# A hybrid decoder layer on eight cores: the weight stream stored partition by partition in HBM

## The chip, the cores and the metric

The kernel runs on all 8 cores of one Trainium2 chip, each core with its own copy of the inputs and its own 32 of the 256 tokens. There is no exchange between cores. The metric is the device time of the slowest core in microseconds (us).

## What is computed

One decoder layer over 256 positions of width 2048, everything in float32. Cut to what matters here:

```python
def reference(x, mem, ...):
    x = layer_norm(ALPHA * x + hybrid_mixer(x, w_in, ...), ...)       # sparse attention and latent attention, gated, projected
    x = layer_norm(ALPHA * x + memory_attention(x, mem, ...), ...)    # 4 heads into 256 memory tokens
    x = layer_norm(ALPHA * x + peer_ffn(x, w_query, keys, u, v), ...) # 16 experts for each of 8 heads, by product keys
```

The first two sub-layers and the query projection of the third read every dense weight once, 194 MB as they are packed here. The third then reads, for each token, 128 rows of `expert_u` and 128 of `expert_v` that are only known once the scores are there:

```python
act = gelu(einsum('chkd,cd->chk', expert_u[e_c], x_c))
out = einsum('chk,chkd->cd', g_c * act, expert_v[e_c])
```

## The kernel before

All dense weights are cut into **units** of 128 partitions x 2048 floats (1 MB, 8 KB for each partition). `STREAM` lists them in the order in which TensorE uses them: 185 units (`WEIGHT_UNITS`). `weight_stream` packs them into one array, `stream`, before the launch. On the chip SyncE (SP) reads that array from its beginning to its end in the loop from L467 on, and puts each unit into a place in SBUF: 10 places of a ring, 6 that it takes over from other tiles as these fall free, and two more (`ring_flat`, `ring_mid`), 18 in all. `slots_of_units` plans, before anything runs, which unit goes where (`SLOT`), which unit must have been used before (`FREE_AFTER`), and how many neighbouring units one DMA brings (`WIDTH`: 1, 2 or 4, so 1, 2 or 4 MB). By that plan 13 DMAs bring one unit, 42 bring two and 22 bring four: 77 DMAs, 185 units.

Ahead of each DMA SP waits until its place is free (`wait_slot_free`, on the semaphore `used`, which TensorE raises after each unit); TensorE waits for the landing of each (`landed`, on `unit_in`). The matmuls on the units are the helpers `quick_unit` (L536, with the core's own 32 tokens), `turned_unit` (L571) and `plain_unit` (L584, both with all 256 tokens or the memory), `hidden_unit` (L558), and the first unit's loop at L709. After the last unit GpSimd gathers the experts' rows with 34 indirect DMAs (L1361) into the same places: 30 of 128 rows of 16 KB (a `u` row and its `v` row side by side in `peer_uv`), and 4 of 128 rows of 8 KB. VectorE multiplies each by the token (L1304), TensorE sums the `v` rows (L873), and after the last the norm and the store of the output end the kernel (L1315 to L1328, L482).

What the change touches is the place of a unit's 128 rows in HBM. Before, the rows of one DMA stand one behind the other: a DMA of `n` units reads one unbroken block of `n` MB, 128 rows of `n` x 8 KB, row `p` for partition `p`:

```python
rows = a["stream"][u * P * UNIT:(u + WIDTH[u]) * P * UNIT].rearrange("(p c) -> p c", p=P)
sp.dma_start(place_of_all(u), rows).then_inc(unit_in[SLOT[u]], 16)
```

For that `weight_stream` turns the units that one DMA brings (its last lines).

Of the kernel before, what the change touches and what calls it, by code (L numbers as in the profile page):

```python
# [26 lines left out]
P = 128  # L27
# [26 lines left out]
UNIT = 2048  # L54
# [44 lines left out]
WEIGHT_UNITS = len(STREAM)  # L99
# [46 lines left out]
def slots_of_units():  # L146

    freed = {k: k - SLOTS for k in range(SLOTS)}
    slots, before, width = [], [], {}
    events = {start for start, _, _ in CLOSED}  # L150
    u = 0
    while u < UNITS_ALL:
        for start, group, until in CLOSED:
            for k in group if u == start else ():
                if until is None:
                    del freed[k]
                else:
                    freed[k] = until
        slot = min(freed, key=freed.get)
        taken = (slot,)  # L160
        for group in TOUCHING:
            n = len(group)
            patience = n if n == 2 else 7
            if (len(taken) == 1 and slot in group and 2 <= u and u + n <= WEIGHT_UNITS and not events & set(range(u + 1, u + n))
                    and (n == 2 or QUADS_FROM <= u < QUADS_TO)
                    and all(k in freed and freed[k] <= max(freed[slot] + patience, -1) for k in group)):
                taken = group
        if u in HELD and len(HELD[u][0]) == 2:
            taken = min((group for group in TOUCHING if len(group) == 2 and all(k in freed for k in group)),
                        key=lambda group: max(freed[k] for k in group))  # L170
        width[u] = len(taken)
        for k in taken:
            slots.append(k)
            before.append(max(freed[j] for j in taken))
        for k in taken:
            freed[k] = u
            u += 1
    return slots, before, width


SLOT, FREE_AFTER, WIDTH = slots_of_units()
# [60 lines left out]
def layer_kernel(nc, a, out):  # L242
    ctx = ExitStack()
    with ctx:
# [12 lines left out]
        def sem(name):  # L257
            return ctx.enter_context(nc.semaphore(name))

        (ring,), (_, x_all, mem_t, x_own, q_t, qn_t, o_nsa, o_mla, merge_nsa, bias) = overlay(  # L260
            "ring", (RING + 6) * UNIT, [("ring", [P, RING + 6, UNIT], F32)],
            [("ring_only", [P, RING, UNIT], F32), ("x_all", [P, KD, T], F32), ("mem_t", [P, KD, T], F32)]
# [94 lines left out]
        unit_in = [sem(f"unit_in{k}") for k in range(SLOTS)]  # L357
# [63 lines left out]
        def place(unit):  # L421

            return slots[SLOT[unit]]

        def place_of_all(unit):

            n = WIDTH[unit]
            return place(unit) if n == 1 else ring[:, SLOT[unit]:SLOT[unit] + n, :].rearrange("p k c -> p (k c)")

        def wait_slot_free(eng, unit):  # L430

            last = FREE_AFTER[unit]
            if last < 0:
                return
            if last < WEIGHT_UNITS:
                eng.wait_ge(used, last + 1)
            elif HELD[last][0] == "u":
                eng.wait_ge(dotted, HELD[last][1] + 1)
            else:
                eng.wait_ge(used, WEIGHT_UNITS + HELD[last][1] + 1)  # L440
# [21 lines left out]
        @block.sync  # L462
        def _(sp):

            sp.dma_start(x_all[:, :, :], a["x_all"]).then_inc(x_in, 16)
            sp.dma_start(x_own[:, :, :], a["x_own"]).then_inc(own_in, 16)
            for u in range(WEIGHT_UNITS):  # L467
                if u == MEM_FROM:

                    sp.wait_ge(used, max(n for n in range(u) if SLOT[n] in SLOT_MEM) + 1)  # L470
                    sp.dma_start(mem_t[:, :, :], a["mem_t"]).then_inc(mem_in, 16)
                if u in WIDTH:
                    wait_slot_free(sp, u)
                if u not in WIDTH:
                    continue
                rows = a["stream"][u * P * UNIT:(u + WIDTH[u]) * P * UNIT].rearrange("(p c) -> p c", p=P)
                sp.dma_start(place_of_all(u), rows).then_inc(unit_in[SLOT[u]], 16)
                if u == 0:
                    for dst, src in const_loads:
                        sp.dma_start(dst, src).then_inc(const_in, 16)  # L480
            sp.wait_ge(normed, 1)
            sp.dma_start(out, res3[:, :]).then_inc(stored, 16)  # L482
            sp.wait_ge(stored, 16)
# [530 lines left out]
        def _(dve):  # L1014
# [222 lines left out]
            def sixteen(lists):  # L1237

                for v, _, s in lists:
                    ins = dve.max(v[:, 0:8], s)  # L1240
                chain.link(ins)
                for v, at, s in lists:
                    ins = dve.max_index(at[:, 0:8], v[:, 0:8], s)
                chain.link(ins)
                for v, _, s in lists:
                    ins = dve.match_replace(s, v[:, 0:8], s, -3e38)
                chain.link(ins)
                for v, _, s in lists:
                    ins = dve.max(v[:, 8:16], s)
                chain.link(ins)  # L1250
                for v, at, s in lists:
                    ins = dve.max_index(at[:, 8:16], v[:, 8:16], s)
                chain.link(ins)
# [116 lines left out]
def units_of(w, slices):  # L1370

    k, n = w.shape
    return w.reshape(k // (slices * P), slices, P, n).transpose(0, 2, 1, 3).reshape(-1, P, UNIT)


def weight_stream(i):
    w_in = i["w_in"][0]
    off_kv, off_gate = D, D + 6 * 2 * HD
    off_mla_q = off_gate + 3 * HEADS
    off_mla_kv = off_mla_q + HEADS * (NOPE + ROPE)  # L1380
    off_merge = off_mla_kv + KV_RANK + ROPE
    mla_q = w_in[:, off_mla_q:off_mla_kv].reshape(D, HEADS, NOPE + ROPE)
    kv = [w_in[:, off_kv + 256 * k:off_kv + 256 * (k + 1)] for k in range(6)]
    gate_cols = w_in[:, off_gate:off_mla_q].reshape(D, 3, STEPS, GRP).transpose(0, 3, 2, 1).reshape(D, 3 * HEADS)
    small = np.concatenate([w_in[:, off_mla_kv + KV_RANK:off_merge], gate_cols,
                            np.zeros((D, P - ROPE - 3 * HEADS), np.float32)], 1)
    parts = {"small": units_of(small, KD), "cmp": units_of(np.concatenate([kv[0], kv[1]], 1), 4),
             "ks": units_of(np.concatenate([kv[2], kv[4]], 1), 4), "vs": units_of(np.concatenate([kv[3], kv[5]], 1), 4),
             "w1k": units_of(i["cmp_k_w1"][0], 8), "w1v": units_of(i["cmp_v_w1"][0], 8),
             "ckv": units_of(w_in[:, off_mla_kv:off_mla_kv + KV_RANK], 4),  # L1390
             "r0": units_of(mla_q[:, :, NOPE:NOPE + HALF].reshape(D, -1), 4),
             "r1": units_of(mla_q[:, :, NOPE + HALF:].reshape(D, -1), 4),
             "mk": units_of(i["mem_w_k"][0], 4), "mv": units_of(i["mem_w_v"][0], 4), "mq": units_of(i["mem_w_q"][0], 4)}
    columns = {"q": w_in[:, 0:D], "n": mla_q[:, :, 0:NOPE].reshape(D, -1), "a": w_in[:, off_merge:off_merge + D],
               "b": w_in[:, off_merge + D:off_merge + 2 * D], "nb": i["w_branch_nsa"][0], "mb": i["w_branch_mla"][0],
               "mix": i["w_mix_out"][0], "mo": i["mem_w_o"][0], "pq": i["peer_w_query"][0]}
    for name, w in columns.items():
        for c in range(4):
            parts[f"{name}{c}"] = units_of(w[:, 512 * c:512 * (c + 1)], 4)
    uk = i["mla_w_uk"][0].reshape(KV_RANK, STEPS, GRP, NOPE).transpose(1, 3, 2, 0).reshape(STEPS, 1, P, UNIT)  # L1400
    uv = i["mla_w_uv"][0].reshape(4, P, STEPS, 512).transpose(2, 1, 0, 3).reshape(STEPS, 1, P, UNIT)
    for s in range(STEPS):
        parts[f"uk{s}"], parts[f"uv{s}"] = uk[s], uv[s]
    units = np.stack([parts[n][m] for n, m in STREAM])
    for u in WIDTH:
        n = WIDTH[u]
        if u < WEIGHT_UNITS and n > 1:
            units[u:u + n] = units[u:u + n].transpose(1, 0, 2).reshape(n, P, UNIT)
    return units.reshape(-1)


def shared_arrays(i):
# [40 lines left out]
```

## Time and profile before

| what | value |
|---|---|
| time, median of 3 runs | 827.89 us (806.39 to 839.28) |
| time of the profiled execution | 811.69 us |
| its span on the slowest core (core 6) | 809.3 us |
| its spans on all cores | 805.2 to 809.3 us |
| busy: PE, DVE, ACT, POOL | 521.7, 209.0, 62.5, 52.5 us |
| moved by the DMA engines | 267.63 MB, mean 331 GB/s |

The span runs from the first to the last instruction of a core. PE is TensorE's matmuls, PEld its weight loads, DVE VectorE, ACT ScalarE, POOL GpSimd, SP SyncE; SPq is SP as it issues DMAs. A row of windows gives, for a stretch of the span, the busy time of each engine with its instructions, the granted TensorE clock as a share of full speed, the mean busy share of the 16 DMA engines, and what they moved.

### The profile page before, as it was taken

Reading aid. Unit: us, or ns where it says so; the run is one execution under the profiler, and the core shown is the slowest. Engines: PE = TensorE matmul, PEld = TensorE weight load, DVE = VectorE, ACT = ScalarE, POOL = GpSimd, SP = SyncE. Lnnn points to the kernel's source line nnn. Section 1 sums busy time; section 2 is a strip of 40 time slices with the busy share of each in tenths; the row PEclk is TensorE's granted clock in tenths of the full one; section 3 lists DMA queues with packets and bytes.
Section 4 is the critical chain, followed back from the end, with each engine's and each line's share of the span. In section 5 each row is a group of like instructions: output and inputs, shape, how many; then the busy total and the mean of one; then the engine's idle time right before and its main releaser. Section 6 shows DMA issues by size and latency. Waiting matters only on the chain.

```text
span 809.3 us, 7378 instructions; the slowest of 8 cores (805.2 to 809.3 us)
## 1 busy us (share of the span) xinstructions
PE 521.7 (64%) x3160; PEld 233.3 (29%) x3160; DVE 209.0 (26%) x499; ACT 62.5 (8%) x166; POOL 52.5 (6%) x50
## 2 busy tenths in 40 slices
PE   0999999789784767569939554486765343323323
PEld 0876753333341322226603111123322000000000
DVE  0101000220230101010100110044584964344445
ACT  0000000210320011010000000011112100000001
POOL 1010000001000000000000000000030351111300
PEclk9999999999998778798978777699855555555555
DMA  8999999999999999999999999999999999999993
GB/s 251 336 333 334 335 339 328 342 330 349 332 341 336 344 329 346 347 342 335 339 341 343 336 341 337 336 340 334 336 343 335 342 340 340 345 336 341 339 336 118
DMA packets 18287, 267.63 MB, mean 331 GB/s; under 512 B 2742, under 2 KB 3227, under 8 KB 3792
## 3 DMA queue, kind: packets, MB, share of 16 engines
q1 hardware_dynamic: 12384, 199.15, 72.8%
q0 software_dynamic: 5296, 67.84, 24.6%
q8 instruction: 25, 0.41, 0.2%
q10 hardware_dynamic: 576, 0.18, 0.1%
q14 instruction: 6, 0.05, 0.0%
HBM read 266.88 MB, written 0.28 MB: 330 GB/s over the span
## 4 chain that ended last, share of the span: by engine, by line
DMA 55%; PE 35%; DVE 6%; ACT 2%; another core or an unknown queue 1%; issue 1%; POOL 0%; SPq 0%; POOLq 0%; DVEq 0%; ACTq 0%
DMA t_ring<-stream 39%; DMA t_ring<-peer_uv,t_experts 11%; PE big L571 10%; PE acc L536 9%; PE big L584 9%; DMA t_ring<-peer_uv,t_last_rows 5%; DVE t_ring L1304 3%; PE big L709 2%; PE big L873 1%; PE acc L558 1%; PE fold L525 1%; PE att L603 1%; DVE t_diag L1310 1%; PE big L632 0%
## 5 line engine op out<-in xcount | busy, mean ns | idle before, releaser
L873 PE MATMUL big<-t_ring,t_diag 128*32 128x512 f32 x256 | 61.9, 1060 | 114.6 <-DVE t_diag L1310 98.5
L536 PE MATMUL acc<-t_ring,t_x_own 128*32 128x512 f32 x528 | 78.3, 687 | 44.2 <-DMA t_ring<-stream 44.2
L1304 DVE CUSTOM_DVE_ANT_0 t_ring<-t_ring,t_x_rep 128x2048 f32<-128x2048 f32 x32 | 73.3, 2290 | 71.2 <-DMA t_ring<-peer_uv,t_experts 70.5
L1031 DVE STREAM_TRANSPOSE t_partial<-acc 128x512 f32<-128x512 f32 (+1 forms) x37 | 25.9, 700 | 202.3 <-PE acc L536 181.8
L1361 POOL DMA_INDIRECT t_ring<-peer_uv,t_experts x30 | 38.1, 1270 | 520.6 <-PE acc L536 423.5
L571 PE MATMUL big<-t_x_all,t_ring 128*128 128x256 f32 x256 | 58.9, 389 | 0.0
L873 PEld LDWEIGHTS big<-t_ring,t_diag 128*32 128x32 f32 x256 | 6.5, 140 | 169.8 <-DVE t_diag L1310 148.8
L571 PEld LDWEIGHTS big<-t_x_all,t_ring 128*128 128x128 f32 x256 | 49.1, 194 | 11.1 <-issue 4.5
L584 PE MATMUL big<-t_ring,t_x_all 128*128 128x512 f32 x112 | 49.9, 599 | 0.0
L536 PE MATMUL acc<-t_ring,t_x_t 128*32 128x512 f32 x160 | 26.0, 790 | 16.3 <-DMA t_ring<-stream 14.3
L536 PE MATMUL acc<-t_ring,t_y_sum 128*32 128x512 f32 x128 | 21.1, 790 | 23.5 <-DMA t_ring<-stream 22.5
L536 PEld LDWEIGHTS acc<-t_ring,t_x_own 128*32 128x32 f32 x528 | 13.7, 116 | 69.9 <-issue 35.5
L536 PE MATMUL acc<-t_ring,t_o_mla 128*32 128x512 f32 x128 | 20.5, 787 | 16.4 <-DMA t_ring<-stream 16.4
L571 PE MATMUL big<-t_mem_t,t_ring 128*128 128x256 f32 x128 | 29.7, 392 | 0.5 <-DMA t_ring<-stream 0.5
L584 PE MATMUL big<-t_ring,t_mem_t 128*128 128x512 f32 x64 | 29.8, 615 | 0.0
L584 PEld LDWEIGHTS big<-t_ring,t_x_all 128*128 128x128 f32 x112 | 20.7, 190 | 29.3 <-issue 29.3
L571 PEld LDWEIGHTS big<-t_mem_t,t_ring 128*128 128x128 f32 x128 | 24.9, 198 | 6.5 <-issue 1.7
L536 PE MATMUL acc<-t_ring,t_o_nsa 128*32 128x512 f32 x128 | 17.7, 675 | 13.9 <-DMA t_ring<-stream 13.9
L709 PE MATMUL big<-t_ring,t_x_all 128*128 128x64 f32 x64 | 13.9, 422 | 18.3 <-DMA t_ring<-stream 18.3
L709 PEld LDWEIGHTS big<-t_ring,t_x_all 128*128 128x128 f32 x64 | 13.7, 332 | 18.3 <-DMA t_ring<-stream 18.3
L1009 ACT ACTIVATE t_gelu<-t_dots 128x1 f32<-128x1 f32 x32 | 6.5, 203 | 162.0 <-DVE t_dots L1304 162.0
L525 PE MATMUL fold<-t_partial,t_fold_m 128*32 128x128 f32 (+1 forms) x296 | 16.4, 294 | 4.0 <-DVE t_partial L1031 4.0
(245 smaller groups left out, 419.7 us busy)
## 6 DMA issues: line engine op xcount, KB each, us to landing
t_ring<-stream SPq DMA_DIRECT2D x22, 4096.0 KB, 31.4
t_ring<-stream SPq DMA_DIRECT2D x42, 2048.0 KB, 31.4
t_ring<-stream SPq DMA_DIRECT2D x5, 1024.0 KB, 27.3
t_ring_mid<-stream SPq DMA_DIRECT2D x4, 1024.0 KB, 30.4
t_ring_flat<-stream SPq DMA_DIRECT2D x4, 1024.0 KB, 32.6
t_x_all<-x_all SPq DMA_DIRECT2D x1, 2048.0 KB, 11.2
t_mem_t<-mem_t SPq DMA_DIRECT2D x1, 2048.0 KB, 19.8
t_bias<-bias_rows POOLq DMA_DIRECT2D x4, 128.0 KB, 11.4
```

The lines of the kernel that those rows point to most:

```text
L525: mm = pe.matmul(dst[i * TOK:(i + 1) * TOK, 0:blocks * TOK], fold_m[:, :], turned[:, :, i, :], start=True, stop=True)
L536: mm = pe.matmul(acc[lit(name) % 2][j * TOK:(j + 1) * TOK, :], tokens[:, GRP * m + j, :], w[:, j * 512:(j + 1) * 512], start=m == 0, stop= ...
L558: mm = pe.matmul(acc[lit(name) % 2][j * TOK:(j + 1) * TOK, 0:CMP_HID], flat[:, kv, pos, :], w[:, i * CMP_HID:(i + 1) * CMP_HID], start=pos ...
L571: mm = pe.matmul(big[b // 2][:, b % 2 * T:(b % 2 + 1) * T], w[:, j * 512 + b * P:j * 512 + (b + 1) * P], x[:, k, :], start=k == 0 and b % ...
L584: mm = pe.matmul(big[t][:, :], x[:, k, t * P:(t + 1) * P], w[:, j * 512:(j + 1) * 512], start=k == 0, stop=k == KD - 1)
L603: mm = pe.transpose(dst[:, b * P:(b + 1) * P], src[:, b * P:(b + 1) * P], ident[:, :])
L709: mm = pe.matmul(big[0][:, t * ROPE:(t + 1) * ROPE], x_all[:, k, t * P:(t + 1) * P], w[:, k * P:k * P + ROPE], start=k == 0, stop=k == KD - 1)
L873: mm = pe.matmul(big[1][q * TOK:(q + 1) * TOK, :], diag[:, pair % 2, j, :], rows[:, q * 512:(q + 1) * 512], start=pair + j == 0, stop=pair ...
L1031: dve.transpose(partial[:, n % 2, 0:cols], acc[n % 2][:, 0:cols]).then_inc(acc_taken[n % 2], 1)
L1304: dve.tensor_tensor_reduce(rows, rows, x2_rep[:, :], 1.0, 0.0, ALU.mult, ALU.add, dots[:, pair, j:j + 1]).then_inc(dotted, 1)
L1310: dve.tensor_scalar(diag[:, pair % 2, j, :], fold_m[:, :], gelu8[:, pair, j:j + 1], gate8[:, pair, j:j + 1], ALU.mult, ALU.mult).then_inc( ...
L1361: pool.indirect_dma_start(to, None, table, bass.IndirectOffsetOnAxis(ap=index, axis=0)).then_inc(rows_in[SLOT[unit]], 16)
```

## The change

The array `stream` becomes a matrix of 128 rows, one for each partition, and 185 x 2048 floats in a row: first partition 0's part of every unit, then partition 1's, and so on. A row is 185 x 8 KB, 1,515,520 bytes. DMA `u` reads columns `u` x 2048 on, of all 128 rows: 128 pieces of 8, 16 or 32 KB that lie 1,515,520 bytes apart, each beginning where the piece of the DMA ahead of it ended. Places, widths, waits, order and the number of DMAs are as before; the bytes that land in SBUF are the same. On each engine the instructions and their order are the same as before, under line numbers lower by one behind L476.

```diff
@@ layer_kernel, SP's loop
                 if u not in WIDTH:
                     continue
-                rows = a["stream"][u * P * UNIT:(u + WIDTH[u]) * P * UNIT].rearrange("(p c) -> p c", p=P)
-                sp.dma_start(place_of_all(u), rows).then_inc(unit_in[SLOT[u]], 16)
+                sp.dma_start(place_of_all(u), a["stream"][:, u * UNIT:(u + WIDTH[u]) * UNIT]).then_inc(unit_in[SLOT[u]], 16)
@@ weight_stream
     units = np.stack([parts[n][m] for n, m in STREAM])
-    for u in WIDTH:
-        n = WIDTH[u]
-        if u < WEIGHT_UNITS and n > 1:
-            units[u:u + n] = units[u:u + n].transpose(1, 0, 2).reshape(n, P, UNIT)
-    return units.reshape(-1)
+    return units.transpose(1, 0, 2).reshape(P, -1)
```

## Rows read from the trace of the kernel before

**Rows 1.** The page: span, and busy tenths, clock and DMA in 40 equal slices.

```profile
span 809.3 us, 7378 instructions; the slowest of 8 cores (805.2 to 809.3 us)
...
PE   0999999789784767569939554486765343323323
...
PEclk9999999999998778798978777699855555555555
DMA  8999999999999999999999999999999999999993
GB/s 251 336 333 334 335 339 328 342 330 349 332 341 336 344 329 346 347 342 335 339 341 343 336 341 337 336 340 334 336 343 335 342 340 340 345 336 341 339 336 118
```

**Rows 2.** Windows of the slowest core: start, stream, gathers, end (columns in its first line).

```profile
core 6: us, PE busy (x) PEld busy (x) DVE busy (x) ACT busy (x) POOL busy (x), PEclk, DMA share, GB/s
...
3.00:20.00 17.00, 1.66 (x8) 1.66 (x9) 0.43 (x1) 1.28 (x1) 0.00 (x0) 1.00 0.95 278
20.00:210.00 190.00, 183.29 (x1006) 107.61 (x1005) 21.30 (x67) 15.25 (x40) 5.66 (x10) 0.98 1.00 336
210.00:600.00 390.00, 259.05 (x1781) 111.44 (x1784) 79.38 (x232) 31.52 (x77) 5.93 (x6) 0.83 1.00 339
600.00:795.00 195.00, 73.08 (x356) 11.52 (x348) 101.71 (x187) 12.74 (x46) 38.71 (x28) 0.51 0.99 338
...
800.00:809.30 9.30, 2.70 (x12) 0.79 (x12) 3.71 (x10) 0.20 (x1) 0.00 (x0) 0.68 0.07 28
```

**Rows 3.** The chain of waits in shares of the span.

```profile
DMA 55%; PE 35%; DVE 6%; ACT 2%; another core or an unknown queue 1%; issue 1%; POOL 0%; SPq 0%; POOLq 0%; DVEq 0%; ACTq 0%
DMA t_ring<-stream 39%; DMA t_ring<-peer_uv,t_experts 11%; PE big L571 10%; PE acc L536 9%; PE big L584 9%; DMA t_ring<-peer_uv,t_last_rows 5%; DVE t_ring L1304 3%; PE big L709 2%; PE big L873 1%; PE acc L558 1%; PE fold L525 1%; PE att L603 1%; DVE t_diag L1310 1%; PE big L632 0%
```

**Rows 4.** The tile `stream`: issues, one waiter (us, times), issue to landing.

```profile
L477 SPq DMA_DIRECT2D t_ring<-stream x69: 327/328/2364, 1.7 to 559.5; - x69
...
  PE acc L536: 111.3, 22
...
DMA to landing us min/median/max: 16.6/31.4/54.5
```

**Rows 5.** What SP's own queue waited for: us in total, times, longest.

```profile
SPq L477 <- PE acc L536: 331.1, 47, 19.4
...
SPq L477 <- PE big L571: 66.0, 5, 27.0
SPq L477 <- PE big L584: 49.4, 4, 24.7
```

**Rows 6.** DMA issues: number, KB each, median us to landing.

```profile
t_ring<-stream SPq DMA_DIRECT2D x22, 4096.0 KB, 31.4
t_ring<-stream SPq DMA_DIRECT2D x42, 2048.0 KB, 31.4
t_ring<-stream SPq DMA_DIRECT2D x5, 1024.0 KB, 27.3
t_ring_mid<-stream SPq DMA_DIRECT2D x4, 1024.0 KB, 30.4
t_ring_flat<-stream SPq DMA_DIRECT2D x4, 1024.0 KB, 32.6
```

**Rows 7.** DMA packets of the core, and the two large queues.

```profile
DMA packets 18287, 267.63 MB, mean 331 GB/s; under 512 B 2742, under 2 KB 3227, under 8 KB 3792
...
q1 hardware_dynamic: 12384, 199.15, 72.8%
q0 software_dynamic: 5296, 67.84, 24.6%
```

**Rows 8.** The chain in order of time, two pieces at its end.

```profile
758.38 41.48 DMA t_ring<-peer_uv,t_last_rows
...
805.95 0.75 DVE t_res L1328
```

## The prediction

> **What bounds the kernel now.** I read the slices of the page first. The DMA row stands at 9 in every slice but the first and the last, and the row below it between 328 and 349 GB/s, whatever PE, VectorE and the clock do in the same slice [rows 1]. So the 16 DMA engines never run dry. The windows say the same in three numbers: 336 GB/s from 20 to 210 us, 339 from 210 to 600, 338 from 600 to 795, at a DMA share of 0.99 to 1.00 [rows 2]. The first two windows hold the weight stream (its last DMA is issued at 559.5 us and lands some 40 us later [rows 4]), the third the gathers.
>
> Then the chain: 55% of the span is DMA, 39% the stream and 16% the gathers, and 35% is PE [rows 3]. PE's share lies mostly in the first 210 us, where PE is busy 183.29 of 190 us [rows 2]. There PE and the DMA engines are both full. From 210 us on PE is busy 259.05 of 390 us and waits for landings, 111.3 us of them at L536 alone [rows 4].
>
> SP is never late. Its queue waits 331.1 + 66.0 + 49.4 = 446.5 us for free places in front of stream DMAs [rows 5], while a DMA takes 31.4 us from issue to landing [rows 4, 6], in which 31.4 x 338 GB/s = 10.6 MB pass: at any time some 10 MB, three or more DMAs, are queued ahead of the newest.
>
> So the time is bytes by rate. 267.63 MB [rows 7] at 338 GB/s are 791.8 us; the rest of the 809.3 us is the slower start (278 GB/s from 3 to 20 us) and the end, in which almost nothing is moved (28 GB/s from 800 us on [rows 2], the last gather landing at 758.38 + 41.48 = 799.9 us and the output written behind it [rows 8]).
>
> **The change part by part.** *Instructions.* None is added, removed or moved, and no semaphore's meaning changes. The 77 issues cost SP 328 ns each, 25 us in all [rows 4]. Should the new address pattern make an issue dearer, even the longest one seen, 2364 ns, taken for all would add 77 x 2.0 = 157 us to an SP that has 446.5 us of waiting, and the 31.4 us of queued work behind each issue hide the delay of one. Cost: 0.
>
> *Packets.* A row of a DMA was an unbroken piece of 8, 16 or 32 KB and still is. The 77 DMAs have 9856 rows; queue q1 counts 12384 packets in 199.15 MB with all the small loads [rows 7], so a row is about one packet, and I expect the same count.
>
> *Where the rows lie.* This is the change. The stream's bytes are 185 units of 1,048,576 B, 193.99 MB, and at the 338 GB/s of its windows they take 573.9 us. Everything hangs on the rate at which the engines read pieces that are 1.5 MB apart and not neighbours. Each per cent of it is 5.7 us, 0.7% of the time; the DMA engines being full, a loss shows in whole.
>
> The trace has no strided stream, but it has the nearest thing: the gathers read 128 rows of 16 KB from wherever the experts lie in a table of 268 MB. These scattered rows come at 338 GB/s between 600 and 795 us, against 336 and 339 for the unbroken blocks [rows 2]. By the queues' rows it is the same: q0 moved 67.84 MB in 24.6% of the engines' span, 67.84 / (0.246 x 809.3) = 340.8 GB/s, q1 199.15 MB in 72.8%, 338.0 GB/s [rows 7]. Going by that pair, scattering the rows costs between +1.7 us (338 for 339) and -4.7 us (340.8 for 338.0, over 573.9 us).
>
> A second comparison lies inside the stream. Before, the distance between rows is the row's own length: 8 KB in 13 DMAs, 16 in 42, 32 in 22 [rows 6]. The narrow ones fill the first 210 us, the wide ones most of what follows, and the rates are 336 and 339 [rows 2]. Distance and length together move the rate by 0.9%.
>
> The far bounds: the lowest full slice of the stream is 328 GB/s, the highest 349 [rows 1]. At 328 the stream takes 591.4 us (+17.5), at 349 555.8 (-18.1). The start gives a still lower rate, 278 GB/s [rows 2], with small packets among the large (2742 of the core's 18287 are under 512 B [rows 7]); at that rate the stream would take 697.8 us (+124). I hold that as the outer end and do not weigh it, since every row here stays 8 KB or longer. A gain isn't kept whole: in the first 210 us PE is busy 96% of the time, so a faster stream would only wait for places there. Of -18.1 us the part behind 210 us counts, 390 of 580, -12.2 us.
>
> I take 0, the value of the nearest row, the gathers.
>
> A rule of the Trainium skill speaks against this: "DMA: Bandwidth & Descriptors", section "Latency and other measured facts", says that copies of 128 rows of 16 KB slow down when rows lie a large power of two apart: 207 GB/s each way at 512 KiB, 164 at 2 MiB, where a pitch with 4 KiB added to a power of two ran in full, 214. An estimate by that page for a pitch between these two would be 573.9 x (214/207 - 1) = +19 us to 573.9 x (214/164 - 1) = +175 us; but the same entry has the padded pitch in full, and 1,515,520 B is 185 times 8 KiB, an odd multiple, so by its last clause nothing is lost. No row of this trace has such a pitch.
>
> **Sum.** 811.69 us (the profiled execution, span 809.3) + 0 = 811.7 us, between -12 and +18. The three timed runs are 806.39, 827.89 and 839.28, so their median stands 2.0% above the profiled execution, and unchanged means both 811.7 and 827.9. As the time I give the middle, 820.
>
> **The rivals.** *A: the pitch gets in its own way (slower).* All rows of a DMA begin at one distance, and the 16 engines walk them together, so unlike in the gathers the same clash, once there, would return in every DMA; and two cores that share memory do it at once. For it: the gathers' rows are spread by chance, so they don't exclude a pattern that is bad by its regularity. Against it: regular distances of 8, 16 and 32 KB ran at 336 to 339 [rows 2, 6], and the new one, an odd multiple of 8 KB, is less regular than these. Price at the lowest slice's rate, 328: +17.5 us, 829.2 on the profile's scale, +2.2%. It decides from 573.9 x 338 / (573.9 + 16.2) = 328.7 GB/s on; above that it stays within 2%. This is also the place of the page's rule above. Chance 0.15.
>
> *B: the unbroken block was the brake (faster).* Before, the engines of a core crowd into 1 to 4 MB; spread over 194 MB they might disturb each other less. For it: q0's 340.8 over q1's 338.0. Against it: the windows of gathers are no faster than those of the stream [rows 2]. Even at 349 GB/s it is -12.2 us, 799.5 or -1.5%, because PE fills the first 210 us; to pass -2% the stream would need some 353 GB/s (573.9 x (1 - 338 / 353) x 390 / 580 = 16.4 us), which no slice shows. Chance of a true gain over 2%: 0.09. Below that it belongs to my forecast.
>
> *C: the change is not what it says.* If the new pattern were cut into smaller pieces, packets would rise above 12384 and the rate would fall towards the start's 278 GB/s: 811.7 + 124 = 936 us. The last dimension is unbroken on both sides, so I give it 0.02.
>
> **How the numbers follow.** Forecast, no change worth 2%: 0.74; A 0.15, B 0.09, C 0.02. A measurement of this kernel can tell about 2% from no change. The range holds the forecast on both scales: from 806.39 with a few us of gain, 803, to 827.89 + 17.5 = 845. That leaves out the large forms of A, C and of B. Faster 0.09, same 0.74, slower 0.17.
>
> **What would show it.** Right: GB/s of 334 to 342 in the windows of 20 to 210 and 210 to 600 us, 12384 packets in q1, a median of about 31 us to landing for the stream's DMAs, SP still waiting over 400 us for places, and the gathers unchanged at 338. Wrong: a stream rate below 329 with gathers at 338 (A), a rate above 350 and PE on the chain beyond 210 us (B), or more packets (C).

## The result, and the profile after

The changed kernel takes 802.06 us (median of 15 runs), the kernel before 806.79 us (15 runs, with the three shown ahead of the prediction among them). Some executions of either kernel take 3 to 5% longer than the rest, and the ratios leave these out. The ratio is 0.9943, with a 95% interval of 0.9927 to 0.996: about 4.6 us faster, well inside 2%, but clear of zero. The profiled execution took 802.91 us. I had said 820 us, 803 to 845, no change. The small gain was not forecast, and the time lies a microsecond below the range.

The page of the changed kernel, in the same lines as [rows 1] and [rows 7]:

```profile
span 800.5 us, 7378 instructions; the slowest of 8 cores (794.7 to 800.5 us)
...
DMA  8999999999899999999999999999999999999993
GB/s 268 345 337 336 342 334 342 350 342 339 288 315 341 339 345 351 344 343 345 343 348 342 346 350 338 345 345 346 342 340 350 343 346 341 347 339 350 343 342 142
DMA packets 18287, 267.63 MB, mean 334 GB/s; under 512 B 2742, under 2 KB 3227, under 8 KB 3792
...
q1 hardware_dynamic: 12384, 199.15, 72.2%
q0 software_dynamic: 5296, 67.84, 24.6%
```

The packets are the same to the last one, so the change does what it says and nothing was cut up. The rates are higher than in [rows 1] in most slices, but two of them, 10 and 11 (200 to 240 us), have fallen to 288 and 315, and at the first of them the DMA row shows an 8. The windows, with the columns of [rows 2]:

```profile
20.00:210.00 190.00, 183.28 (x997) 107.24 (x997) 20.59 (x66) 14.25 (x40) 5.65 (x10) 0.97 0.97 334
210.00:600.00 390.00, 266.13 (x1816) 114.32 (x1816) 86.34 (x263) 33.31 (x80) 6.67 (x7) 0.83 0.99 343
...
660.00:720.00 60.00, 19.35 (x80) 2.02 (x80) 24.39 (x29) 1.93 (x10) 9.36 (x10) 0.50 1.00 343
```

Behind 210 us the stream runs at 343 GB/s instead of 339 [rows 2]. Ahead of it the DMA share is 0.97 and the rate 334 against 336: on this core, the slowest, the engines ran dry for a while. These two traces come from different executions and perhaps different chips; their spans differ by 8.8 us, twice what the timed comparison gives. So the rows of one chip, below, carry the reading, not these.

SP waits as before and the landings come sooner than in [rows 4, 6]:

```profile
SPq L476 <- PE acc L535: 326.2, 47, 18.7
```

```profile
t_ring<-stream SPq DMA_DIRECT2D x22, 4096.0 KB, 30.4
t_ring<-stream SPq DMA_DIRECT2D x42, 2048.0 KB, 28.2
```

### The profile page after: what moved, and what is told of

It reads as the page before. It is cut to its first block, busy times and chain, and to the rows that moved or that the text cites. A ratio compares the mean times of both kernels' runs of the same rounds, so it can differ in the third digit from the quotient of the medians.

```text
span 800.5 us, 7378 instructions; the slowest of 8 cores (794.7 to 800.5 us)
## 1 busy us (share of the span) xinstructions
PE 523.0 (65%) x3160; PEld 235.2 (29%) x3160; DVE 209.4 (26%) x499; ACT 62.5 (8%) x166; POOL 51.2 (6%) x50
## 4 chain that ended last, share of the span: by engine, by line
DMA 56%; PE 38%; DVE 3%; ACT 2%; issue 1%; POOL 0%; SPq 0%; POOLq 0%; DVEq 0%; ACTq 0%
DMA t_ring<-stream 35%; DMA t_ring<-peer_uv,t_experts 16%; PE big L570 11%; PE acc L535 9%; PE big L583 9%; DMA t_ring<-peer_uv,t_last_rows 5%; PE big L708 2%; PE big L872 1%; PE acc L557 1%; DVE t_ring L1303 1%; PE big L631 1%; PE fold L524 1%; PE att L602 1%; ACT t_probs L908 1%; PE att L654 0%
## 5 line engine op out<-in xcount | busy, mean ns | idle before, releaser
L535 PE MATMUL acc<-t_ring,t_x_t 128*32 128x512 f32 x160 | 23.6, 725 | 13.2 <-DMA t_ring<-stream 11.2
L535 PE MATMUL acc<-t_ring,t_o_mla 128*32 128x512 f32 x128 | 18.3, 711 | 17.9 <-DMA t_ring<-stream 17.9
L583 PEld LDWEIGHTS big<-t_ring,t_x_all 128*128 128x128 f32 x112 | 20.7, 190 | 29.3 <-issue 29.3
L524 PEld LDWEIGHTS fold<-t_partial,t_fold_m 128*32 128x32 f32 x296 | 8.8, 121 | 34.7 <-DVE t_partial L1030 17.9
```

Source lines behind the costliest of these rows:

```text
L524: mm = pe.matmul(dst[i * TOK:(i + 1) * TOK, 0:blocks * TOK], fold_m[:, :], turned[:, :, i, :], start=True, stop=True)
L535: mm = pe.matmul(acc[lit(name) % 2][j * TOK:(j + 1) * TOK, :], tokens[:, GRP * m + j, :], w[:, j * 512:(j + 1) * 512], start=m == 0, stop= ...
L583: mm = pe.matmul(big[t][:, :], x[:, k, t * P:(t + 1) * P], w[:, j * 512:(j + 1) * 512], start=k == 0, stop=k == KD - 1)
```

## The experiments

Two kinds of kernel were run: the whole kernel with another layout of the stream, and the stream alone. Chips differ, as will be seen, so only what ran on one chip is compared. There were five sets: e1 to e4, e5 to e8, e9 to e12, e13 to e16, e17 and e18, each on a chip of its own.

### The change again, and two other layouts (e1 to e4)

**e1**: the changed kernel as it is.

> The changed kernel as it is, beside the kernel before on one chip, as the yardstick for its neighbours. All theories: ratio 0.994, within 0.992 to 0.996. Windows from 210 to 580 us at 341 to 344 GB/s where the kernel before had 338 to 340, and a DMA share under 1.00 between 20 and 210 us. If the gathers (660 to 770 us) again run above the 339 to 343 GB/s of before, part of the difference between the two traces isn't the stream's layout.

Measured: ratio 1.001 (0.9994 to 1.0026). On this chip the kernel before needs 811 to 814 us, and the change gives nothing. The gathers ran at 338 to 340 GB/s on all eight cores, and the stream behind 210 us at 337 to 339. All theories had missed.

**e2**: blocks as before, each row followed by 4 KB that nobody reads. Against the kernel before, cut to SP's loop (`weight_stream` lays the rows out to match):

```diff
-                rows = a["stream"][u * P * UNIT:(u + WIDTH[u]) * P * UNIT].rearrange("(p c) -> p c", p=P)
+                at, pitch = ROW_OF[u]      # pitch = WIDTH[u] * UNIT + 1024
+                rows = a["stream"][at:at + P * pitch].rearrange("(p c) -> p c", p=P)[:, 0:WIDTH[u] * UNIT]
```

> Blocks as before, one for each DMA, but each row is followed by 4 KB that nobody reads: rows 12, 20 or 36 KB apart instead of 8, 16 or 32. Theory 'round distances' (the gain comes from rows that no longer lie a power of two apart): ratio 0.994, as the changed kernel. Theory 'spread' (the gain comes from 128 rows that lie over 194 MB and not in 1 to 4 MB): ratio 1.000, since the blocks stay small. Theory 'continuation' (each partition's reads go on where the last stopped): 1.000.

Measured: 0.9966 (0.9946 to 0.9986). A little faster where the matrix wasn't. No theory had this: it is short of the 0.994 of "round distances", and more than the 1.000 of the other two.

**e3**: the matrix, with the DMAs' columns in a mixed order.

```diff
-                sp.dma_start(place_of_all(u), a["stream"][:, u * UNIT:(u + WIDTH[u]) * UNIT]).then_inc(unit_in[SLOT[u]], 16)
+                sp.dma_start(place_of_all(u), a["stream"][:, AT[u] * UNIT:(AT[u] + WIDTH[u]) * UNIT]).then_inc(unit_in[SLOT[u]], 16)
```

> The matrix of the changed kernel, but the 77 DMAs' columns stand in a mixed order along each row (DMA i takes place i*31 mod 77), so that no DMA goes on where the one ahead stopped. Theory 'continuation': ratio 1.000. Theories 'spread' and 'round distances': 0.994, as the distances between the rows of a DMA are unchanged.

Measured: 1.0007 (0.999 to 1.0025), the same as e1. On this chip it makes no difference whether a DMA goes on where the last one stopped; but as e1 had no gain here, this could not show whether a gain survives the mixing. It decides nothing about "continuation".

**e4**: the matrix with rows of 256 units, of which 185 are filled. Against the changed kernel:

```diff
-    return units.transpose(1, 0, 2).reshape(P, -1)
+    rows = np.zeros((P, 256 * UNIT), np.float32)
+    rows[:, 0:WEIGHT_UNITS * UNIT] = units.transpose(1, 0, 2).reshape(P, -1)
+    return rows
```

> The matrix with rows of 256 units, of which 185 are read: rows exactly 2 MiB apart. My rival A (a regular distance gets in its own way), which did not decide at 185 units, should decide here if a round distance is what it needs: by the estimate from the Trainium skill (DMA: Bandwidth & Descriptors, Latency and other measured facts) the stream at 164/214 of its rate costs 175 us, ratio about 1.2. Theory 'spread' alone, without any harm from round distances: 0.994.

Measured: 1.6891 (1.6762 to 1.702), a median of 1378.85 us. My estimate of about 1.2 was far too small. From the page of e4, queue q1 and the rate by slices, and its windows:

```profile
GB/s 165 160 158 181 162 155 163 137 152 164 138 166 194 154 183 194 166 206 170 169 157 168 169 157 171 168 157 180 197 172 168 182 188 288 334 246 341 338 343 236
...
q1 hardware_dynamic: 12384, 199.15, 82.2%
```

```profile
20.00:210.00 190.00, 118.70 (x610) 83.30 (x610) 7.49 (x18) 4.85 (x11) 2.96 (x5) 0.80 0.98 162
210.00:580.00 370.00, 181.51 (x813) 71.60 (x813) 30.36 (x107) 23.57 (x66) 2.70 (x5) 0.69 1.00 164
```

Same packets, same bytes, DMA share 0.98 and 1.00, and half the rate, until the gathers at the end are back at 341. That is how a bad distance looks: the engines show as full, and only the GB/s tell that each packet takes twice as long. From the chain's side it is PE that waits, 473.6 us for the stream in place of 111.3 [rows 4]:

```profile
PE acc L535 <- DMA t_ring<-stream: 473.6, 46, 24.2
```

### The stream alone (e5 to e8, e12, e16 to e18)

SP issues the same 77 DMAs into the same 18 places and waits only until what a place held has landed. All computation of the layer, all other loads and the gathers are left out; the output is zeros.

> The stream alone, in blocks as before: the same 77 DMAs into the same 18 places, SP waiting only for the landing of what a place held before; no other load, no gathers and no computation of the layer, and zeros as output. This is the pure price of the layout. At the 338 GB/s of the windows the 193.99 MB take 573.9 us, so 575 to 585 us with start and end. It is the yardstick for the three below.

> The stream alone from the matrix of the changed kernel, all else as in e5. Theory 'layout pays' (scattering the rows raises the memory's rate, and the first chip's 0.994 came from that): at least 1% below e5, 6 us, since nothing else binds here. Theory 'no layout effect' (a distance of 185 units is as good as blocks, and 0.994 is of one chip or of where the arrays came to lie): within 0.5% of e5.

> The stream alone from padded blocks (rows 12, 20 or 36 KB apart). Theory 'round distances cost a little even in blocks' (e2 gave 0.9966): 0.5 to 1% below e5. Theory 'no layout effect': within 0.5% of e5.

> The stream alone from rows of 256 units and 4 KB, so 2 MiB and 4 KB apart, all else as in e5. At exactly 2 MiB the stream ran at 162 to 174 GB/s in e4. If the round distance alone is the harm, 4 KB more restore the rate: within 2% of e6. If it is the width of the span (256 MB in place of 194) or the distance as such, it stays near 170 GB/s, some 1140 us.

> The stream alone from rows of 192 units, so 1,572,864 bytes apart (3 x 512 KiB), seven units more than the changed kernel's 185; compare with e6. Rival A in its milder form: if what harms is a distance that is a multiple of a large power of two, this one, a multiple of 512 KiB, is clearly slower than e6 though it is nearly as long; between e6's 576 us and the 2 MiB rate's 1140 us. If only exact powers of two harm, it stays within 1% of e6.

> The stream alone from rows of 193 units (193 x 8 KiB apart). If e12's 633 us against e6's 576 came from the distance being a multiple of 512 KiB, this odd multiple of 8 KiB is back within 1% of 576 us; if it came from rows longer than what is read, it stays near 620.

> The stream alone in blocks, as e5, for e18 on the same chip. 574 to 581 us.

> The stream alone from the matrix, as e6. Theory 'the layout's whole gain is in the transfers themselves': 4 to 5 us below e17, as in the whole kernel on the chip of e14. Theory 'the transfers alone gain less, and the rest comes about beside the kernel's own pauses and other traffic': 2 us below e17 again. If the kernel before takes 811 us or more on this chip and e18 equals e17, the chip decides.

| run | distance of the rows | median us | all runs us |
|---|---|---|---|
| e5 | blocks: 8, 16, 32 KB | 578.54 | 577.46 to 579.92 |
| e6, chip of e5 | matrix, 185 x 8 KiB | 576.33 | 576.09 to 577.51 |
| e7, chip of e5 | padded blocks: 12, 20, 36 KB | 577.22 | 576.21 to 577.47 |
| e8, chip of e5 | matrix, 2 MiB and 4 KB | 603.72 | 601.97 to 605.71 |
| e12 | matrix, 192 x 8 KiB = 3 x 512 KiB | 633.00 | 620.18 to 657.59 |
| e16 | matrix, 193 x 8 KiB | 579.84 | 578.46 to 580.54 |
| e17 | blocks | 578.50 | 577.78 to 578.85 |
| e18, chip of e17 | matrix, 185 x 8 KiB | 577.32 | 575.63 to 580.21 |

Of the expectations, those of e5, e16 and e17 held. The matrix and the padded blocks alone gained 0.4% and 0.2% (e6, e7), where "layout pays" and "round distances" asked for 1% and 0.5%; both lie within the 0.5% of "no layout effect". In e8 neither theory had the size: 4.8% over e6, not at most 2% and not 1140 us. In e12 rival A's milder form came true. In e18 the gain was 1.2 us, nearer to the 2 us of the second theory than to the 4 or 5 of the first.

A distance that isn't bad and one that is, by one window each (e16, then e12):

```profile
210.00:560.00 350.00, 0.00 (x0) 0.00 (x0) 1.00 1.00 342
```

```profile
210.00:560.00 350.00, 0.00 (x0) 0.00 (x0) 1.00 1.00 319
```

A matrix of 192 units takes 8 to 14% longer than e6 over its four runs, one of 193 units 0.6%, though its rows are longer. These are three chips, but chips differ by 1%, not by 8. So it is the distance, and not the length of the row or the parts that aren't read. 192 x 8 KiB is a multiple of 512 KiB; whether a smaller power of two would do the same harm was not tried. At 2 MiB half the rate is gone (e4), and 4 KB more give most of it back, to 4.8% above e6.

The matrix of 185 units beats the blocks by 2.2 us in one pair and 1.2 us in the other. The effect is small and of one sign, but the runs overlap in the second pair and just touch in the first. This is less than the 5 us of the whole kernel.

### Does a busy PE cost part of the gain? (e9 to e11)

**e9** is the changed kernel; **e10** and **e11** are the kernel before and the changed kernel with slices 1 and 2 of 4 left out of every heavy unit.

```diff
@@ turned_unit
-                for j in range(4):
+                for j in (0, 3):
                     k = 4 * m + j
@@ plain_unit
-                for j in slices:
+                for j in [j for j in slices if j in (0, 3)]:
```

> The changed kernel once more, since the chip of e1 to e4 gave 1.001 where the first comparison gave 0.994, and the stream alone gains 0.4% from the matrix (e6 against e5, 2.2 us, 0.27% of the whole). Theory 'small layout effect, and the rest is the chip': between 0.994 and 1.001, and 0.997 if the stream's 2.2 us come through in whole. Theory 'a true 0.57% that one chip hides': 0.994 or lower where the kernel before runs at 804 to 807 us.

> The kernel before, with half of the slices of the heavy units (all 256 tokens or the memory) left out: two of four slices, so part of each of these products is missing. PE no longer fills the first 210 us. If the DMA engines alone set the time there, it stays within 0.3% of the kernel before (1.000): nothing of PE's 183 us was on the path. If PE held the stream back, it is faster. It is the yardstick for e11.

> The changed kernel with the same slices left out. My prediction said that of a faster stream the part in the first 210 us is lost to a busy PE. If so, e11 against e10 gains more than e9 against the kernel before, by about half as much again (580/390). If e11 to e10 is the same ratio as e9, PE's load costs no part of the gain.

Measured against the kernel before: e9 0.9952 (0.9935 to 0.997), e10 0.9953 (0.994 to 0.9966), e11 0.9925 (0.9903 to 0.9948). So the gain is back on this chip. e9 fits "small layout effect", and its interval just reaches the 0.994 of "a true 0.57%" too. Taking half of the heavy matmuls away alone gives as much as the change, more than the 0.3% that DMA engines as the only limit allowed: PE does hold the stream back in part. With them away the change gives 0.9925 / 0.9953 = 0.9972, 2.3 us, which is what the stream alone gave. My expectation, half as much again as e9, fell: the gain became smaller, if anything.

The windows of e10 and of e11, 20 to 210 and 210 to 580 us, each on its slowest core:

```profile
20.00:210.00 190.00, 157.24 (x823) 81.75 (x822) 25.16 (x85) 18.52 (x49) 5.67 (x10) 0.78 1.00 340
210.00:580.00 370.00, 247.70 (x1610) 97.88 (x1610) 66.75 (x177) 26.51 (x63) 0.65 (x1) 0.74 1.00 344
```

```profile
20.00:210.00 190.00, 144.22 (x828) 77.33 (x827) 25.14 (x85) 18.52 (x49) 5.66 (x10) 0.89 1.00 343
210.00:580.00 370.00, 235.91 (x1618) 93.37 (x1622) 69.29 (x193) 27.41 (x65) 2.93 (x3) 0.79 0.99 344
```

With PE light the layouts differ ahead of 210 us (340 and 343) and not behind it (344 and 344).

### Before, after and padded blocks on one chip (e13 to e15)

> The kernel before, unchanged, for its trace on the chip of e14, and as a measure of what the comparison gives when nothing differs. Ratio 1.000 within 0.002. If the rates of e14's stream in the windows 20 to 210 and 210 to 580 us are above these by 0.5% or more, the layout's gain stands in the trace; if the gathers (660 to 770 us) differ as well, it is not the stream's alone.

> The changed kernel on the chip of e13. Theory 'small layout effect of some chips': 0.994 to 0.997 where the kernel before takes under 808 us, 1.000 where it takes 811 or more. Theory 'chance of the session': anything from 0.994 to 1.001 without regard to that.

> Padded blocks in the whole kernel (as e2) on the chip of e13 and e14. Theory 'round distances': within 0.002 of e14's ratio. Theory 'spread over 194 MB': 1.000.

Measured: e13, the kernel before against itself, 0.9997 (0.9981 to 1.0013), so the comparison is good to 0.2%. e14, the changed kernel, 0.9938 (0.9924 to 0.9953), on a chip where the kernel before takes 802 to 807 us, as "small layout effect of some chips" has it. e15, padded blocks, 0.9935 (0.9916 to 0.9954). Rows 12, 20 or 36 KB apart, in blocks of at most 4.7 MB, give the same gain as rows 1.5 MB apart over 194 MB, as "round distances" has it. Spread is not what pays. What the two share is that the rows no longer lie exactly 8, 16 or 32 KB apart. That this is the cause follows from what was ruled out; no run varied the distance inside the blocks alone by other amounts.

Now the traces can be compared. Core 2 of e13, then of e14: the windows of the stream's two parts and of the gathers.

```profile
20.00:210.00 190.00, 181.94 (x1003) 106.25 (x1006) 22.72 (x70) 15.58 (x41) 5.67 (x10) 0.98 1.00 341
210.00:580.00 370.00, 251.51 (x1710) 107.44 (x1710) 66.07 (x184) 28.16 (x69) 0.00 (x0) 0.82 1.00 343
660.00:770.00 110.00, 36.48 (x152) 3.82 (x152) 47.25 (x55) 3.65 (x18) 18.19 (x17) 0.50 0.99 347
```

```profile
20.00:210.00 190.00, 181.71 (x1024) 106.02 (x1024) 24.00 (x79) 16.59 (x43) 5.67 (x10) 1.00 1.00 343
210.00:580.00 370.00, 252.05 (x1714) 108.48 (x1714) 70.26 (x199) 29.90 (x73) 2.79 (x3) 0.83 0.99 344
660.00:770.00 110.00, 34.71 (x144) 3.50 (x144) 46.84 (x54) 3.65 (x18) 17.38 (x16) 0.50 0.99 345
```

On this core the stream gains 2 and 1 GB/s, the gathers nothing (347 and 345). Over the eight cores the means are 339.0 and 339.6 GB/s from 20 to 210 us, 341.8 and 344.4 from 210 to 580: nearly the whole difference lies behind 210 us. It stands in the issue rows of the tile `stream` too, here again of core 2 in e13, then in e14. The last number of times in a row is the last issue; `t_ring_mid` takes its last unit early, `t_ring_flat` a little later, and `t_ring` takes the last DMA of the stream:

```profile
L477 SPq DMA_DIRECT2D t_ring<-stream x69: 327/328/2260, 1.7 to 554.1; - x69
L477 SPq DMA_DIRECT2D t_ring_mid<-stream x4: 327/328/767, 14.0 to 156.3; - x4
L477 SPq DMA_DIRECT2D t_ring_flat<-stream x4: 327/384/613, 109.1 to 240.0; - x4
```

```profile
L476 SPq DMA_DIRECT2D t_ring<-stream x69: 327/328/3162, 1.7 to 547.7; - x69
L476 SPq DMA_DIRECT2D t_ring_mid<-stream x4: 328/328/679, 14.8 to 156.6; - x4
L476 SPq DMA_DIRECT2D t_ring_flat<-stream x4: 327/470/653, 110.0 to 237.7; - x4
```

Core 2 is not typical at the third row. The means of the three times over the eight cores say when the gain is made:

| last issue into | e13, before | e14, after | e15, padded blocks |
|---|---|---|---|
| `t_ring_mid` | 156.4 us | 156.7 us | 156.5 us |
| `t_ring_flat` | 239.9 us | 240.2 us | 239.0 us |
| `t_ring` | 554.1 us | 549.6 us | 548.6 us |

These are one execution of each. Up to 240 us the changed kernel is not ahead at all, at the last issue by 4.4 us, and the spans' means, 798.9 and 794.8 us, differ by 4.1 us. So the gain is made in the stream, all of it behind 240 us. Ahead of that PE sets the pace at which places fall free: in the kernel before, the chain of waits in the first 210 us is the stream's DMAs for 7.9% and PE for most of the rest, and from 210 to 600 us the stream's DMAs for 76.5%. With a light PE the same place shows a gain: `t_ring_flat` takes its last unit at 239.6 us in e10 and at 235.8 us in e11, means of eight cores again.

The stretch from 195 to 215 us shows what becomes of faster transfers while PE is full. Core 7 of e13, of e14:

```profile
195.00:215.00 20.00, 15.02 (x90) 5.99 (x90) 4.86 (x20) 6.08 (x15) 0.00 (x0) 1.00 1.00 366
```

```profile
195.00:215.00 20.00, 18.20 (x95) 6.95 (x93) 3.60 (x14) 4.36 (x9) 0.00 (x0) 1.00 0.84 295
```

Before, the DMA engines are full; after, they are busy 0.84 of it, while PE has more to do in it, 18.20 us in place of 15.02. As I read it, the stream had caught up with PE, the places were full, and SP had nothing to issue. This core is the extreme: over all eight the share is 0.87 to 1.02 in e13 and 0.84 to 1.01 in e14, in the mean 0.96 and 0.93. In e11, with a light PE, it is 0.99 to 1.01 on every core.

What a dry core leaves, the other core of its pair (0 and 1, 2 and 3, and so on) takes. In the first trace of the changed kernel core 6 has a share of 0.81 and 284 GB/s in this stretch, and core 7, with a share of 0.99, moves 371 GB/s. In e10, where no core of the eight is dry there, each moves 344 to 353. So a dry stretch of one core is only in part a loss for the chip.

## Why the prediction was wrong, point by point

**What bounds the kernel** held behind 240 us. The packets and the wait of SP for places came out as said (326.2 us for 331.1 at the largest), and there a higher rate passed into the time. In the first 240 us it did not: "the time is bytes by rate" is wrong there, since a full share of the DMA engines is not the limit while PE sets the pace. The signs that I had named for being right did not all come: behind 210 us the stream ran at 343 GB/s, over the 342 that I allowed.

**The step that failed** is "I take 0, the value of the nearest row, the gathers". The term that I bounded by -12 and +18 us measured -4.6 us, and the "few us of gain" below 806.39, with which the range ended at 803, were 3.4 us and too few. I had both ends of the truth on paper: the windows' pair gave +1.7 us, the queues' pair (340.8 against 338.0 GB/s) -4.7 us. I took the pair that said nothing, though it rested on whole GB/s, where one unit is 1.7 us. A range of -4.7 to +1.7 called for a centre below nothing. That the queues' pair fits is no proof of its reasoning, though: padded blocks, which scatter nothing, gain as much (e15).

**The second comparison was misread.** Distances of 8, 16 and 32 KB ran at 336 to 339, and from that I concluded that regular distances do no harm. They are all round, so the rows could not show what another one would give. By e15 the three together lose 0.65% of the time on that chip; which of them does was not tried.

**Rival B** had the direction but the wrong cause (crowding into 1 to 4 MB) and the wrong sorting: I let everything below 2% belong to "no change", so a true gain of 0.6% had no case of its own. Its cap by a full PE was right: in e14 the stream is not ahead at 240 us, and with a light PE (e11) it is, by 3.8 us. The total does not follow this simple sum, though: with a light PE it gains less and not more (e9 to e11).

**Rival A**, a distance that gets in its own way, is real and did not decide at this distance. The argument against it, an odd multiple of 8 KiB, held at the two such distances that were run: 185 units, and 193 units with 579.84 us, against 633.00 us for 192 units and 1.69 times the whole kernel's time for 256. That an odd multiple of 8 KiB counts as a padded distance was my own step from the page's figures. The Trainium skill, "DMA: Bandwidth & Descriptors", section "Latency and other measured facts", gives 164 of 214 GB/s at 2 MiB and the full rate at 4 MiB and 4 KiB, for copies between tensors in HBM. The signs agree with these runs. The sizes differ: half the rate at 2 MiB (157 to 174 GB/s over the cores), and at 2 MiB and 4 KiB a remaining loss of 4.8%.

**The price of A** was too small besides: I priced it at the lowest slice of the trace, +17.5 us. With seven more units in a row it would have been some 57 us (633.00 less 576.33, on different chips), and with 256 it was over 500. No slice of a trace bounds a clash that the trace doesn't contain.

**The time.** I took the middle between the profiled 811.69 and a median of 827.89. That median of three was no good base: the median of fifteen is 806.79. That shift of 13 us, not the layout, put 820 too high. The range's lower end was built on 806.39, which was right, and failed by the layout's term. The lowest of the three runs, 806.39, less the queues' 4.7 us, would have said 801.7.

**What stays open.** (1) Why one chip gave nothing (1.001) when the first comparison and two other chips gave 0.994 to 0.995. That chip was slower before the change too, 811 to 814 us against 802 to 807, gathers at 338 to 340 GB/s; padded blocks still gave 0.9966 there. (2) Why the whole kernel gains 4 to 5 us when the stream alone and the kernel with a light PE gain 1 to 2.3. In e10 the blocks ran at 344 GB/s behind 210 us, in e13, on another chip, at 339 to 343. It may be that blocks suffer more beside the whole kernel's load; no run isolates it. (3) The mechanism in the memory: the runs show which distances cost, not why. (4) Where the arrays lie: no run moved them and left the distances alone, so a part of 0.6% could come of that.

## What to carry to other kernels

Where the DMA engines are full, read GB/s and not their share, and work out the distance between the rows of a DMA before an array is stored by partitions: 185 and 193 units were good, 192 cost the stream alone 8 to 14%, and 256 halved its rate, with the share at 0.94 or more on every core. Ask first, though, whether the DMA engines are on the chain in each stretch: a share of 1.00 beside a full PE was no limit here. Where two readings of one trace give +1.7 and -4.7 us for the same term, the forecast lies between them and not at the comfortable one. 4 KB behind each row of a block did as well as the matrix, for 77 x 128 x 4 KB = 40 MB more in HBM, and keeps the distance off the round ones by design; but behind rows of 2 MiB the same 4 KB left 4.8%.

## What the runs showed of the hardware that was not expected

- Rows exactly 2 MiB apart: 162 GB/s and 164 GB/s in e4's windows, with the other cores between 157 and 174, against 335 to 339 on the same chip in e1.
- A loss already at an odd multiple of 512 KiB: 3 x 512 KiB ran at 319 GB/s against 342 at 193 x 8 KiB (e12, e16), and its runs spread from 620 to 658 us where those of every other run of the stream alone stay within 5 us.
- Chips differ by 1% for one and the same program: the kernel before took 811 to 814 us on one and 802 to 807 us on another. The transfers differ with them: gathers at 338 to 340 GB/s on the first (e1) and 344 to 347 on the second (e13).
- The two cores of a pair share what they can move: from 195 to 215 us a core with a full share of its engines moved 344 to 353 GB/s beside a full neighbour (e10), and 379 (core 2) and 371 (core 7) beside one at 0.91 and 0.81 (changed kernel).
